# Forget sums of the even attention spread by DMA and folded into one VectorE pass

**Profile.** The page is one execution under the profiler, slowest core; times in us unless marked ns, Lnnn a source line. Parts: engine busy times, 40 slices in busy tenths (PEclk is TensorE's granted clock), DMA queues, the critical chain, the costliest instruction groups (busy, mean ns, idle before and its releaser), DMA issues.

```text
span 2507.3 us, 37165 instructions
## 1 busy us (share of the span) xinstructions
PE 2425.2 (97%) x13763; PEld 2147.9 (86%) x13763; DVE 1657.3 (66%) x2737; ACT 1169.9 (47%) x2117; POOL 142.6 (6%) x216
## 2 busy tenths in 40 slices
PE   7999999999999999999999999999999899999998
PEld 5999987887777899988789998877878678999887
DVE  6777647667676877755687775574236968777545
ACT  4545435334355554534545553453233654554444
POOL 1000001100002000001100000010001410000000
PEclk9999999999999999999999999999997999999999
DMA  4333334412303233333523333443343043333335
GB/s 131 101 85 85 101 129 158 130 50 77 111 19 126 75 85 87 90 128 134 160 76 85 85 85 126 134 155 106 109 126 118 10 143 85 85 85 85 110 133 176
DMA packets 260290, 261.89 MB, mean 104 GB/s; under 512 B 25695, under 2 KB 214127, under 8 KB 260128
## 3 DMA queue, kind: packets, MB, share of 16 engines
q1 hardware_dynamic: 255520, 244.35, 32.3%
q0 software_dynamic: 4320, 14.27, 1.7%
q10 hardware_dynamic: 288, 1.10, 0.1%
HBM read 249.11 MB, written 10.58 MB: 104 GB/s over the span
## 4 chain that ended last, share of the span: by engine, by line
PE 81%; DVE 10%; ACT 3%; issue 2%; DMA 2%; POOL 1%; SPq 0%; DVEq 0%; ACTq 0%
PE ps L987 13%; PE ps L989 13%; PE ps L988 13%; PE ps L1045 5%; PE ps L1047 5%; PE ps L1046 5%; PE ps L1460 2%; PE ps L1104 2%; PE ps L1462 2%; PE ps L1461 2%; PE ps L1106 2%; PE ps L1105 2%; PE ps L980 2%; PE ps L2060 1%; PE ps L1997 1%
## 5 line engine op out<-in xcount | busy, mean ns | idle before, releaser
L987 PE MATMUL ps<-xb,w_all 128*128 128x320 f32 x2176 | 673.6, 310 | 9.2 <-ACT scratch L720 6.7
L989 PE MATMUL ps<-xb,w_all 128*128 128x320 f32 x2176 | 673.1, 309 | 0.0
L988 PE MATMUL ps<-xb,w_all 128*128 128x320 f32 x2176 | 673.0, 309 | 0.0
L548 DVE TENSOR_TENSOR w_all<-raw,w_all 128x1024 fp32r<-128x1024 f32 (+1 forms) x202 | 205.7, 1018 | 352.6 <-ACT w_all L558 196.9
L987 PEld LDWEIGHTS ps<-xb,w_all 128*128 128x128 f32 x2176 | 409.1, 188 | 12.1 <-issue 12.1
L988 PEld LDWEIGHTS ps<-xb,w_all 128*128 128x128 f32 x2176 | 409.0, 188 | 0.0
L989 PEld LDWEIGHTS ps<-xb,w_all 128*128 128x128 f32 x2176 | 409.0, 188 | 0.0
L542 ACT ACTIVATE w_all<-raw 128x1024 fp32r<-128x1024 f32 (+1 forms) x202 | 180.5, 894 | 428.1 <-PE ps L1047 237.4
L651 DVE TENSOR_TENSOR w_all<-raw,w_all 128x512 fp32r<-128x512 f32 x364 | 251.4, 691 | 145.4 <-ACT w_all L644 144.4
L644 ACT ACTIVATE w_all<-raw 128x512 fp32r<-128x512 f32 x364 | 229.3, 630 | 181.9 <-PE ps L989 138.7
L1045 PE MATMUL ps<-w_all 128*128 128x512 f32 x528 | 205.9, 390 | 0.9 <-DVE w_all L563 0.9
(11 more groups left out here) (382 smaller groups left out, 4186.0 us busy)
## 6 DMA issues: line engine op xcount, KB each, us to landing
raw<-in_w_ffn_out SPq DMA_DIRECT2D x176, 512.0 KB, 3.3
raw<-in_w_ffn_in SPq DMA_DIRECT2D x120, 512.0 KB, 4.4
gain<-in_w_ffn_in SPq DMA_DIRECT2D x56, 512.0 KB, 4.2
raw<-in_w_in_odd SPq DMA_DIRECT2D x56, 256.0 KB, 2.7
raw<-in_w_out_even SPq DMA_DIRECT2D x16, 512.0 KB, 3.4
raw<-in_w_out_odd SPq DMA_DIRECT2D x16, 512.0 KB, 3.5
raw<-in_w_in_even SPq DMA_DIRECT2D x24, 256.0 KB, 2.7
gain<-in_norm_g POOLq DMA_DIRECT2D x11, 512.0 KB, 6.4
```

What stands on the lines that cost most here:

```text
L548: return nc.vector.tensor_tensor(lo, raw[:, RAW[u][0], 0:n], hi.bitcast(F32), ALU.subtract)
L987: nc.tensor.matmul(dst, wl, xh[:, k, :], start=fresh and k == 0, stop=False, skip_group_check=True)
L988: nc.tensor.matmul(dst, wh, xl[:, k, :], start=False, stop=False, skip_group_check=True)
L989: mm = nc.tensor.matmul(dst, wh, xh[:, k, :], start=False, stop=(k == HK - 1), skip_group_check=True)
```

**Timings so far.**

| what | value |
|---|---|
| median of 3 runs | 2510.0 us (2509.54 to 2510.12) |
| span of the profiled execution | 2507.3 us |
| TensorE matmul busy | 2425.2 us (97%) |
| TensorE weight load busy | 2147.9 us (86%) |
| VectorE busy | 1657.3 us (66%) |
| ScalarE busy | 1169.9 us (47%) |
| TensorE on the chain that ended last | 81% |
| VectorE and ScalarE on that chain | 10% and 3% |

**Computes.**

```python
logf = jax.nn.log_sigmoid(f_logit + b_f)                     # (B, T, 8 heads)
c_all = jnp.cumsum(jnp.concatenate([flogf_past, logf], axis=1), axis=1)
c_q, c_keys = c_all[:, P:], c_all                            # P past positions, 0 for the prompt
s = jnp.einsum('bqhd,bkhd->bhqk', q, k_all)
s = s + c_q[query] - c_all[key]                              # one value for a row, one for a column
s = jnp.where(query_pos >= key_pos, s, -1e30)
p = jax.nn.softmax(s, axis=-1)
out = jnp.einsum('bhqk,bkhd->bqhd', p, v_all)
```

**Modification.** The 128-row sums are no longer made by TensorE for each head. In the projection stage twelve accumulated products make the cumulative sums once, with heads (or samples and heads) on the partitions and keys along the row. ScalarE copies them out, three DMAs write them to DRAM, and broadcasting DMAs read them back into all rows that need them: two for each prompt head, into three buffers in rotation, and sixteen small ones for the samples. VectorE adds the mask into these buffers once a head. One VectorE operation then adds the decay to the scores, negates, writes the result to SBUF and takes its minimum; the exponent is taken with scale -1. The prompt's key blocks are reordered so that the masked block can be shared, which splits the score matmul of two of the four query blocks in two.

```diff
-        def pe_sums(pe, h):
-            if h:
-                pe.wait_ge(nc_done, h)
...
-            for kb in range(NP):
-                first = 0 if h < DENSE else kb
-                for b in range(first, kb + 1):
-                    mm = nc.tensor.matmul(bank(6, P, kb * P), lgn[:, b, h:h + 1].to_broadcast([P, P]),
-                                          con[:, C_UT:C_UT + P] if b == kb else ones,
-                                          start=(b == first), stop=(b == kb))
-            mm.then_inc(nc_mm, 1)
...
+        KEYS = [(0,), (1, 0), (2, 0, 1), (0, 1, 2, 3)]
+        def key_runs(i):
+            return {0: [(0, 0, 1)], 1: [(0, 1, 1), (1, 0, 1)], 2: [(0, 2, 1), (1, 0, 2)], 3: [(0, 0, 4)]}[i]
+        def decay_of(i, h):
+            d = decay[h % 3]
+            return {0: d[:, 0:1], 1: d[:, 1:4:2], 2: d[:, 2:5], 3: d[:, 3:7]}[i]
...
-            nc.tensor.matmul(bank(sc_bank(n, 0), w), qTE[pb:pb + 64, c, i * P:(i + 1) * P],
-                             kTE[pb:pb + 64, c, 0:w], start=True, stop=True).then_inc(qk_mm, 1)
+            for at, kb, blocks in key_runs(i):
+                mm = nc.tensor.matmul(bank(sc_bank(n, 0), blocks * P, at * P), qTE[pb:pb + 64, c, i * P:(i + 1) * P],
+                                      kTE[pb:pb + 64, c, kb * P:(kb + blocks) * P], start=True, stop=True)
+            mm.then_inc(qk_mm, 1)
...  the samples: three matmuls and a masking operation go
-                    if not odd:
-                        nc.tensor.matmul(dst, nlb, kts[s % 2][:, CL, :], start=False, stop=False)
-                        nc.tensor.matmul(dst, lfp_b, kts[s % 2][:, CL + 1, :], start=False, stop=False)
-                        mm = nc.tensor.matmul(dst, prod, ones3[:, 0:PAST + TS], start=False, stop=True)
...
-                    link(dve, nc.vector.tensor_tensor(bank(b, TS, PAST), bank(b, TS, PAST), con[:, C_NS:C_NS + TS], ALU.add))
+                    nc.vector.tensor_tensor_reduce(sp_[:, 0, :], bank(b, PAST + TS), s_decay[:, s, :], -1.0, -NEG,
+                                                   ALU.add, ALU.min, rneg[:, 0, j:j + 1]).then_inc(smax_done, 1)
...  the prompt, VectorE
-                nc.vector.scalar_tensor_tensor(s_t[:, 0:w], bank(sc_bank(n, odd), w), cq[:, i, h:h + 1],
-                                               negc[:, (h + 1) % 2, 0:w], ALU.add, ALU.add).then_inc(s_read, 1)
-                dve.wait_ge(s_read, g + 1)
-                link(dve, nc.vector.tensor_tensor(s_t[:, i * P:w], s_t[:, i * P:w], con[:, C_NT:C_NT + P], ALU.add))
-                nc.vector.tensor_reduce(rneg[:, 0, r], s_t[:, 0:w], AX.X, ALU.max, negate=True).then_inc(s_ready, 1)
+                nc.vector.tensor_tensor_reduce(view(att, n % 4 * 512, i + 1, P),
+                                               bank(sc_bank(n, odd), w).rearrange("p (b n) -> p b n", n=P),
+                                               decay_of(i, h), -1.0, -NEG, ALU.add, ALU.min,
+                                               rneg[:, 0, r]).then_inc(s_ready, 1)
+            def hide(h):
+                d = decay[h % 3]
+                dve.wait_ge(forget_in[h % 3], 32 * (h // 3 + 1))
+                nc.vector.tensor_tensor(d[:, 0:3], d[:, 0:3], con[:, C_NT:C_NT + P].unsqueeze(1).to_broadcast([P, 3, P]),
+                                        ALU.add).then_inc(forget_done, 1)
+                nc.vector.tensor_tensor(d[:, 6], d[:, 6], con[:, C_NT:C_NT + P], ALU.add).then_inc(forget_done, 1)
...
+                if not odd and j < NSTEP - NP and st[j][1] == 1:
+                    hide(st[j][2] + 1)
...  the sums, made once between the blocks of the projection
+        def pe_row_sums(pe):
+            pe.wait_ge(logf_done, 1)
+            pe.wait_ge(i_done, 2)
+            for i in range(NP):
+                for b in range(i + 1):
+                    mm = nc.tensor.matmul(ps[0:NH, 7, i * P:(i + 1) * P], lgn[:, b, :],
+                                          con[:, C_UT:C_UT + P] if b == i else ones, start=(b == 0), stop=(b == i))
+            mm.then_inc(rows_mm, 1)
+            pe.wait_ge(lf_in, 16)
+            nc.tensor.matmul(ps[0:NS * NH, 6, 0:PAST], lfp.rearrange("p s h -> p (s h)"), con[:, C_SL:C_SL + PAST],
+                             start=True, stop=True)
+            nc.tensor.matmul(ps[0:NH, 6, PAST:PAST + NS * TS], lgn[:, NP, :], con[:, C_UB:C_UB + NS * TS],
+                             start=True, stop=True).then_inc(rows_mm, 1)
...  the loads
+        def sp_decay(sp, h):
+            if h == 0:
+                sp.wait_ge(rows_saved, 16 * 3)
+            elif h == 2:
+                sp.wait_ge(sot_mm, 1)
+            elif h > 2:
+                sp.wait_ge(s_ready, NP * (h - 2))
+            for first, blocks in ((3, 4), (0, 3)):
+                sp.dma_start(decay[h % 3][:, first:first + blocks, :].rearrange("p b n -> p (b n)"),
+                             row_save[h, 0:blocks * P].partition_broadcast(P)).then_inc(forget_in[h % 3], 16)
...
+            sp.wait_ge(ya_done, CL)
+            for h in range(NH):
+                sp.dma_start(s_decay[TS * h:TS * (h + 1), :, 0:PAST],
+                             past_save[:, h, :].partition_broadcast(TS)).then_inc(past_in, 16)
+            sp_decay(sp, 0)
+            sp_decay(sp, 1)
             sp_caches(sp, 0)
```

More of the change, by code:

```diff
@@ L176, in build_trunk @@
         tok = at_byte("tok", 0, [P, NT, D], back=4 * BLOCK)
+        forget = at_byte("forget", 0, [P, 2 * HK * HT], back=6 * BLOCK)
         x = at_byte("x", 4 * NT * D, [P, NT, D])
@@ L181, in build_trunk @@
         w_all = at_byte("w_all", 4 * W_ALL, [P, W_ALL], F32R)
-        att = at_byte("att", 0, [P, 3456], back=4 * (W_ALL - 4 * BW))
+        att = at_byte("att", 0, [P, W_ALL - 4 * BW], back=4 * (W_ALL - 4 * BW))
         w_f32 = at_byte("w_f32", 0, [P, W_ALL], back=4 * W_ALL)
@@ L252, in build_trunk @@
         lsz, lst1, lst2, lst3 = (small[:, 144 + 44 * i:188 + 44 * i] for i in range(4))
-        cq = view(small, 480, NP, NH)
         h0a = small[:, 320:328]
@@ L296, in build_trunk @@
         e_abs, e_exp = sem("e_abs"), sem("e_exp")
-        cq_mm, cq_done = sem("cq_mm"), sem("cq_done")
         conv_done, gate_mm = sem("conv_done"), sem("gate_mm")
@@ L316, in build_trunk @@
         lam_exp, lam_sum = sem("lam_exp"), sem("lam_sum")
-        nc_mm, nc_done = sem("nc_mm"), sem("nc_done")
-        lgn_carried = sem("lgn_carried")
-        qk_mm, s_read, s_ready, p_done, c_done = sem("qk_mm"), sem("s_read"), sem("s_ready"), sem("p_done"), sem("c_done")
+        rows_mm, rows_out, rows_saved = sem("rows_mm"), sem("rows_out"), sem("rows_saved")
+        forget_in = [sem("forget_in%d" % i) for i in range(3)]
+        forget_done = sem("forget_done")
+        past_in, new_in = sem("past_in"), sem("new_in")
+        qk_mm, s_ready, p_done, c_done = sem("qk_mm"), sem("s_ready"), sem("p_done"), sem("c_done")
         pt_mm, pt_done, pv_mm, o_done = sem("pt_mm"), sem("pt_done"), sem("pv_mm"), sem("o_done")
@@ L338, in build_trunk @@
         lfp = view(arena, at, NS, NH)
-        prod = view(arena, at + 64, P)
-        nlb = view(arena, at + 192, P)
-        lfp_b = view(arena, at + 320, P)
+        new_b = view(arena, at + 64, P)
+        sp_odd_sample = view(arena, at + 192, 1, PAST + TS)
         lgn = view(arena, at + 448, NT, NH)
@@ L358, in build_trunk @@
         sub_g = small[:, 124:125]
-        negc = view(scratch, 0, 2, 512)
+        row_save = nc.dram_tensor("forget_rows", (NH, SEQ), F32, kind="Internal").ap()
+        row_sums = forget[0:NH, 2 * 7 * P:2 * 7 * P + SEQ]
+        past_save = nc.dram_tensor("past_sums", (NS, NH, PAST), F32, kind="Internal").ap()
+        new_save = nc.dram_tensor("new_sums", (NH, NS * TS), F32, kind="Internal").ap()
+        past_sums = forget[0:NS * NH, 2 * 7 * P + SEQ:2 * 7 * P + SEQ + PAST]
+        new_sums = forget[0:NH, 2 * 7 * P + SEQ + PAST:2 * 7 * P + SEQ + PAST + NS * TS]
+        s_decay = view(att, 1152, NS, PAST + TS)
+        decay = [view(forget, 0, 7, P), view(forget, 7 * P, 7, P), view(scratch, 0, 7, P)]
         stE = view(att, 0, 4, 512)
@@ L369, in build_trunk @@
         s_sa = [att[:, 3088:3344], gain[:, 1, 288:544]]
-        s_sat = [view(att, 2016, P), gain[:, 1, 544:672]]
+        kts_even = [view(att, CL * (PAST + TS) * i, CL, PAST + TS) for i in range(2)]
+        s_sat = [view(att, 3344, P), gain[:, 1, 544:672]]
         PN_AT = (2144, 2048)
         PN_BANK = (5, 6)
-        ones3 = con[:, C_ONE:C_ONE + 2 * P]
         cosb = view(con, C_COS, NT, 8)
@@ L436, in sp_pairs, with sp_rows @@
                 tile(c, 1)
-        def sp_rows(sp, u0, w, blocks, rows, width=BW):
+        def sp_rows(sp, u0, w, blocks, rows, width=BW, between=None):
             for b, c0 in enumerate(blocks):
@@ L444, in sp_rows @@
                     sp_unit(sp, u0 + b * rows + j, None, wb[:, j, :])
+                if between and b == 0:
+                    between()
                 with sp.Fori(1, full, 1) as it:
@@ L510, in _, with later_heads @@
```

(122 more changed lines are left out.)

4 lines of the change are left out of this document (removed).

**After the run.** Run time went down by 0.74%.

At full TensorE clock the changed kernel takes 0.9926 of the time of the kernel before (95% interval 0.9919 to 0.9934): about 2490 us against 2509 us, some 18.5 us less. This ratio rests on 10 of its 21 executions (2487.9 to 2493.4 us); the other 11 took 2525.5 to 2530.3 us, which none of the 21 of the kernel before did (2504.3 to 2511.6 us), so that the plain medians are 2525.5 and 2509.0 us and say the opposite.

A forecast was written before the change was run, and what follows sets the result against it. The prediction took the chain of waits in both attention stages to run mostly through TensorE, so removed TensorE work pays: -14.5 - 6 + 1 + 2.5 = -17 us, giving 2493 us, range 2487 to 2500 us.

The forecast's parts named there:

- The sums in the prompt: Prompt attention: 112 TensorE matmuls for all heads, busy 16.7 us, go; 14.5 us of that counted as gain.
- other work would inherit this stretch: Prompt attention: one early head's 4.56 us instead of 2.43 us looked like slower clock after a wait, passing to other work.
- Head 2's broadcast: Early prompt: its load starts only once sample results leave the buffer; VectorE waits at step 5, 2.5 us cost allowed.
- ScalarE's wait in the projection: Projection: ScalarE must wait for the once-made sums in the middle of its lead over TensorE, 1 us cost.
- The samples: Sample attention: bias matmuls go, 0.76 us of a 3.57 us period; TensorE stays the limit, 8 x 0.76 = 6 us gain.
- VectorE's saving: Prompt: VectorE loses the reduction (15.6 us) and the mask, gains one mask addition a head; off the chain.

The follow-up runs named there:

- the second profile: The changed kernel run once more with nothing edited, profiled in an execution of 2489.14 us; 2488.91 us in 4 runs, ratio 0.9921.

**Why the prediction was right in time, and which of its steps missed.**

I forecast 2493 us (2487 to 2500) and faster, and at full clock the kernel takes about 2490 us. The main cause was named rightly: TensorE bounds the even attention, and its work on the forget sums is gone. When the 112 sum matmuls alone were put back beside the new data path, the kernel took 2499.7 us against 2488.9 us: 10.8 of the gain of 18.5 to 21 us. The second cause, which I had put at nothing, is the one VectorE operation in place of three, worth 4 to 6 us, part of it half clock; the rest is mainly the samples.

The first sample scores start 0.8 us later, and the output projection starts at 742.8 us before and 721.7 us after, 21.1 us earlier. The traces of two more kernels lie between: with the sum matmuls put back it starts at 733.0 us, and with the sums and also three VectorE operations at 738.6 us. So 11.3 us are the sums, less what they had hidden. The next step is 5.6 us, but not all of it is VectorE's: 0.9 us of it stand ahead of the prompt's first scores, and 2.1 us are half clock that only the trace with three operations has (3.87 in place of 2.43 us for a group of sums, 1.72 in place of 1.10 us for the last value products), which leaves 2.6 us of waits. The last 4.2 us are 2.8 us up to the prompt's first scores, the samples above all, and 1.4 us in the prompt, where the kernel before ran longer at half clock.

- **The sums in the prompt, forecast as 14.5 us: right in kind, nearly in size.** At full clock they are 13.9 us of the chain, and putting them back costs 10.8 us. The 20 matmuls that took 4.56 us in the kernel before had run at half clock, and I held that other work would inherit this stretch. At full clock nothing did, and that is 2.1 us more; in other executions other work inherited it for the whole stage.
- **Head 2's broadcast, forecast as a cost of 2.5 us: mis-sized.** VectorE did wait 2.8 us for it, and no other head waited, but TensorE, which sets the time, had other work meanwhile and lost 0.2 us. A wait of VectorE was put into the sum as if it were one of TensorE.
- **ScalarE's wait in the projection, forecast as 1 us: near, but not measured by itself.** The start of the samples moved by 0.8 us, and by 0.8 to 1.7 us in the five other traces with the new data path. The once-made sums take 3.0 us on the chain where the kernel before has a group of 2.1 us, and 0.4 us of ScalarE's copies follow them; a piece of half clock in the kernel before, near 620 us (granted 0.67 in 620 to 625 us), hides part of it.
- **The samples, forecast as 6 us on the ground that TensorE stays the limit: mis-sized.** The sample period went from (662.82 - 641.30) / 6 = 3.59 us to (660.29 - 641.98) / 6 = 3.05 us in the trace after, 0.54 us of the 0.76 us that the three bias matmuls took; the sample stage less head 0's sums is 4.0 us shorter. The long wait for the second sample's scores was there already, 1.20 us before (first line) and 1.15 us after. New are short waits of TensorE at the fourth, fifth and sixth sample, 1.1 us together, of which two are shown:

```profile
641.30 1.22 PE L1696 MATMUL ps<-att 128*128 128x144 f32 x8 [1.20 <-ACT att L1781]
...
646.90 0.66 PE L1722 MATMUL ps<-con,raw 128*128 128x128 f32 x4 [0.58 <-DMA raw<-in_cache_fox_k]
...
651.69 1.25 PE L1738 MATMUL ps<-att 128*128 128x144 f32 x8 [0.32 <-ACT att L1815]
```

The first of them is for the load of the cached keys, the others for the loop through VectorE and ScalarE. That loop was close behind TensorE already: in the kernel before it filled 1.6 us of each 3.6 us on the chain of waits.
- **VectorE's saving, forecast as off the chain: wrong.** This is the step that failed. In the kernel before, the three operations (0.76 + 0.30 + 0.70 us for a 512-wide block) stand on the chain at the first step and in two short stretches. I had seen these and did not price them. With the sums present, the three operations in place of one cost 4.4 us (2504.1 against 2499.7 us), or 6.4 us if each is taken against the kernel before in its own session; part of this is the half clock that follows the wait at the first step. The one operation and its accumulator read take 18.3 us in the stage and the mask additions 6.7 us, where the three had taken 17.4 + 9.3 + 15.6 = 42.3 us. What the one operation is worth without the sums and at full clock was not measured, as that kernel ran at half clock.

The Trainium skill (VectorE: DVE Perf Modes, on the errata of trn2) gives (N + 151) / 0.96 ns for a float32 addition, which is an estimate of 557 ns for 384 elements and of 291 ns for 128. The traces have 554 ns for the mask addition of 384 and 292 ns for the old one of 128, so they agree.

That the time came out inside the range is in part luck, as the misses cancel: 2 us too much for the samples and up to 3.7 us too much for the sums, against 4 to 6 us missing for VectorE and 2.3 us of cost too much for the broadcast. What I left out altogether is the risk. The profiled execution of the changed kernel took 2529 us, and 10 more of the 21 took 2525 us or more, because TensorE's clock went to 1.2 GHz and stayed there for most of the attention: from near 665 to 764 us in the profiled execution; the mean granted clock is 0.972 to 0.977 in all eleven, and 0.990 to 0.993 in the ten others. In the kernel before, such a fall (near 681 us) was over behind the next group of sums, some 7 us later (granted 0.50 from 682 to 688 us, 0.96 from 688 to 690 us). With three operations and no sums, all four runs took 2525 us or more; the sums of one head, 20 full 128 x 128 products, put into that kernel made it 2503.2 us (10 runs, none above 2507.5 us). So the removed sums had been 14 us of work to be saved, and had also, unseen, kept a stretch of half clock short.

**What to carry to other kernels.**

Price every wait that the chain shows for an engine, even three short ones, before calling that engine's saving free, and when a TensorE load goes, ask which loop of two other engines is just behind it. When TensorE work that looks redundant is taken out of a long stage, look at the granted clock of several executions before and after: in this kernel the change gains 0.7% with the clock up and loses 0.8% with it down (2528 against 2509 us). A late load that one engine waits for costs what the limiting engine loses by it, and no more: here 0.2 us of 2.8 us.

**What the runs showed of the hardware.**

- **TensorE can be busy without a gap and keep half clock.** In the changed kernel's profiled execution it was busy 20.00 of 20 us in each window from 680 to 760 us, at a granted clock of 0.50. Its matmuls there were scores from 64 rows, transposes, and value products of 64 columns, by turns. The clock came back at 764 us, 5 us after the last scores, with transposes and value products alone; in the kernel with one head's sums it came back behind 20 full 128 x 128 products, issued at half clock in 4.56 us, and then stayed up through the same mixture until just before the output projection (1.00 in each window from 700 to 730 us). The Trainium skill (TensorE: Matmul & The Clock Gate, Part 1) has the same two levels, 1.2 and 2.4 GHz, and says that "activity releases the throttle". The two levels agree with these rows; that TensorE's activity releases it does not, over these 80 us and more, and here the measurement decides.
- **The fall follows a wait, but not every time.** In the kernel before and in the one with sums and three operations it came just behind the first step's wait for VectorE (677.7 to 680.7 us, and 675.0 to 677.9 us). With the sums and one operation there is no such wait, and the clock was 1.00 throughout the profiled attention. Yet in the kernel before TensorE waited 1.2 us up to 739.9 us, more than at the first step, and kept 1.00. The unedited changed kernel fell in some executions and not in others, with the same waits; what decides between them stays open.
- **How long a broadcast takes differs.** A row of DRAM broadcast into 128 partitions landed in 3.7 us (256 KB) and 4.7 us (192 KB, issued second), each the median of six in the changed kernel's first profile, against 6.4 us for a broadcast of 512 KB in the kernel before. Head 2's, the one that VectorE waited for, is not among them: in the second profile it stood on the chain of waits for 5.8 us, while the DMA engines were busy for 0.9 to 1.0 of the time between 670 and 676 us. Whether that load is the cause was not tried.
